# One decoder layer on one core: a side branch's page fetches moved to ScalarE's queue, row-group products for the new states, and VectorE adding the second FFN product from PSUM

## The diff under test

Three things are changed. The side branch's loads (page table, positions, cmp_w1 and the pages) are issued from ScalarE's stream, where `fetch` stands ahead of the first chunk and behind a chunk's first side step, in place of SyncE's stream between the stages. The second product of the FFN is added to x by VectorE straight from the bank, in place of a copy by ScalarE and an addition by GpSimd; GpSimd still adds up the 16 tiles for the mean, in `add_up`, after the last chunk. The new states are made from products over 32 rows (four sequences each) that alternate between rows 0 to 31 and 32 to 63 and between banks 4 and 5; a group waits for all states of the group before it.

```diff
--- before.py
+++ after.py
@@ -102,7 +102,7 @@
     c[:, K_NEW + 16:K_NEW + 32] = own
     c[:, K_NEW + 32:K_NEW + 48] = np.where(n < NC, 0.0, NEG)
     for b in range(NB):
-        c[b * TS:(b + 1) * TS, K_SEQ + b] = 1.0
+        c[b * TS:(b + 1) * TS, K_SEQ + b % 4] = 1.0
     return c
 
 
@@ -405,35 +405,35 @@
                                            "pos_placed"))
         self.bias_taken, self.cleared = L.sem("blocks_bias_taken"), L.sem("blocks_cleared")
 
-    def load_w1(self, sp, n):
+    def load_w1(self, act, n):
         L = self.L
         if n:
-            sp.wait_ge(self.hidden, 1)
-        sp.dma_start(self.w1, L.A["cmp_w1"][0, n].rearrange("(l p) m -> p l m", p=P)).then_inc(self.w_in, 16)
-
-    def sync(self, sp, h):
+            act.wait_ge(self.hidden, 1)
+        act.dma_start(self.w1, L.A["cmp_w1"][0, n].rearrange("(l p) m -> p l m", p=P)).then_inc(self.w_in, 16)
+
+    def fetch(self, act, h):
 
         L = self.L
         if h == 0:
-            sp.dma_start(L.table[:], L.A["page_table"].rearrange("b p -> (b p)").unsqueeze(0)
-                         ).then_inc(self.table_in, 16)
-            sp.dma_start(self.pos, L.A["cmp_pos"][0].rearrange("s (l a) d -> (s l) (a d)", a=2)
-                         ).then_inc(self.pos_in, 16)
-            sp.wait_ge(self.table_in, 16)
+            act.dma_start(L.table[:], L.A["page_table"].rearrange("b p -> (b p)").unsqueeze(0)
+                          ).then_inc(self.table_in, 16)
+            act.dma_start(self.pos, L.A["cmp_pos"][0].rearrange("s (l a) d -> (s l) (a d)", a=2)
+                          ).then_inc(self.pos_in, 16)
+            act.wait_ge(self.table_in, 16)
         if h == 1:
-            self.load_w1(sp, 0)
+            self.load_w1(act, 0)
         if h == 5:
-            self.load_w1(sp, 1)
+            self.load_w1(act, 1)
         for j in (2 * h, 2 * h + 1):
             n, b = j // NB, j % NB
             if j >= 4:
-                sp.wait_ge(self.turned, j - 3)
+                act.wait_ge(self.turned, j - 3)
             for g in range(NPG):
-                page = sp.value_load(L.table[0:1, b * NPG + g:b * NPG + g + 1], min_val=0,
+                page = act.value_load(L.table[0:1, b * NPG + g:b * NPG + g + 1], min_val=0,
                                      max_val=L.A["cache_cmp_kv"].shape[1] - 1)
                 src = L.A["cache_cmp_kv"][0, bass.ds(page, 1), :, n].rearrange("o (m a) k d -> (o m) a k d", a=2)
                 for r in range(2):
-                    sp.dma_start(self.rows[j % 4][g * 64:(g + 1) * 64, :, r], src[:, r]
+                    act.dma_start(self.rows[j % 4][g * 64:(g + 1) * 64, :, r], src[:, r]
                                  ).then_inc(self.rows_in[j % 4], 16)
 
     def tensor(self, pe, h):
@@ -511,13 +511,12 @@
     nc = L.nc
     wi = L.A[w_in][0].rearrange("(k p) n -> p k n", p=P)
     wo = L.A[w_out][0].rearrange("(c k p) n -> p (c k) n", p=P, k=FC)
-    q0, own0, y0, h0, sums0 = L.q, L.q_own, L.y, L.h, L.sums
+    q0, own0, h0, sums0 = L.q, L.q_own, L.h, L.sums
     per = FC + KD // 2
     hh = L.at(name + "_hh", M_HH, [P, FC, T], F32R)
     hl = L.at(name + "_hl", M_HL, [P, FC, T], F32R)
 
     gate, up, hid = (L.proj[:, i] for i in range(3))
-    part = [L.proj[:, 3 + a] for a in range(2)]
     product, hi_done = L.sem(name + "_product"), L.sem(name + "_hidden_hi")
     with nc.Block() as block:
         @block.sync
@@ -529,12 +528,8 @@
 
             before.sync(sp, lambda a: load_unit(L, sp, q0, a, wi[:, :, a * D_FF:a * D_FF + P], KD))
             for c in range(CH):
-                if side:
-                    side.sync(sp, 2 * c)
                 with sp.Fori(0 if c else 1, FC) as f:
                     load_in(c, f)
-                if side:
-                    side.sync(sp, 2 * c + 1)
                 with sp.Fori(0, KD // 2) as n:
                     for a in range(2):
                         load_unit(L, sp, n + (c * per + (FC + q0)), a,
@@ -543,13 +538,27 @@
 
         @block.vector
         def _(dve):
+            def take(n, q, a):
+
+                dve.wait_ge(L.multiplied[a], q + 2)
+                x = L.xT[:, bass.ds(n * 2 + a, 1), :]
+                dve.scalar_tensor_tensor(out=x, in0=L.bank[a][:, 0:T].rearrange("p (o t) -> p o t", o=1), scalar=0.5,
+                                         in1=x, op0=ALU.mult, op1=ALU.add).then_inc(L.taken[a], 1)
+
             before.vector(dve, lambda a: split_unit(L, dve, q0, a, L.loaded, 16, own0, KD))
             for c in range(CH):
-                with dve.Fori(0 if c else 1, FC) as f:
+                with dve.Fori(1, FC) as f:
                     split_pair(L, dve, f + (c * per + q0), L.loaded, 16, f + (c * per + own0), KD)
-                with dve.Fori(0, KD // 2) as n:
-                    split_pair(L, dve, n + (c * per + (FC + q0)), L.loaded, 16,
-                               n + (c * per + (FC + own0)), FC)
+                q, own = c * per + FC + q0, c * per + FC + own0
+                split_pair(L, dve, q, L.loaded, 16, own, FC)
+                with dve.Fori(1, KD // 2) as n:
+                    for a in range(2):
+                        take(n - 1, n + (q - 1), a)
+                        split_unit(L, dve, n + q, a, L.loaded, 16, n + own, FC)
+                for a in range(2):
+                    take(KD // 2 - 1, q + KD // 2 - 1, a)
+                    if c < CH - 1:
+                        split_unit(L, dve, q + KD // 2, a, L.loaded, 16, own + KD // 2, KD)
 
         @block.tensor
         def _(pe):
@@ -583,6 +592,8 @@
         @block.scalar
         def _(act):
             before.scalar(act)
+            if side:
+                side.fetch(act, 0)
             for c in range(CH):
                 with act.Fori(0, FC) as f:
                     act.wait_ge(L.multiplied[0], f + (c * per + (q0 + 2)))
@@ -592,9 +603,9 @@
                     act.activation(up, L.bank[1][:, 0:T], ACT.Copy).then_inc(L.taken[1], 1)
                 if side:
                     side.scalar(act, 2 * c)
-                with act.Fori(0, KD // 2) as n:
-                    take_parts(L, act, part, n + (c * per + (FC + q0)), n + (c * (KD // 2) + y0), 0.5)
-                if side:
+                    side.fetch(act, 2 * c + 1)
+                    if c < CH - 1:
+                        side.fetch(act, 2 * c + 2)
                     side.scalar(act, 2 * c + 1)
 
         @block.gpsimd
@@ -613,14 +624,9 @@
                                        ALU.subtract).then_inc(L.hidden_made, 1)
                 if side and c == 0:
                     side.gpsimd(pool)
-                if c < CH - 1:
-                    with pool.Fori(0, KD // 2) as n:
-                        add_parts(L, pool, part, n + (c * per + (FC + q0)), n)
-                    continue
-                add_last_parts(L, pool, part, c * per + FC + q0, c * (KD // 2) + y0, sums0)
+            add_up(L, pool, (CH - 1) * per + FC + q0, sums0)
     L.q += CH * per
     L.q_own += CH * per
-    L.y += CH * KD // 2
     L.h += FT
     L.sums += 1 + KD
 
@@ -653,6 +659,16 @@
             pool.wait_ge(L.added[a], y + n + 2)
             pool.wait_ge(L.sum_added, sums0 + 2 * n + a + 1)
             pool.tensor_tensor(L.total, L.total, x, ALU.add).then_inc(L.sum_added, 1)
+
+
+def add_up(L, pool, q, sums0):
+
+    pool.memset(L.total, 0.0).then_inc(L.sum_added, 1)
+    for n in range(KD // 2):
+        for a in range(2):
+            pool.wait_ge(L.taken[a], q + n + 2)
+            pool.wait_ge(L.sum_added, sums0 + 2 * n + a + 1)
+            pool.tensor_tensor(L.total, L.total, L.xT[:, 2 * n + a], ALU.add).then_inc(L.sum_added, 1)
 
 
 def rsqrt_steps(L, act, dve, var, work, done, n0, part, eps):
@@ -880,7 +896,8 @@
     v_gla_s = at("v_samples", M_DE, [P, GH * DV])
     sq = at("gla_sq", M_DE + 4096, [P, 2, T])
     st = [at(f"state{i}", (M_QL, M_ROPE)[i], [P, NB, DV]) for i in range(2)]
-    k_one = [at(f"k_one{i}", (M_QL + 8192, M_GW2)[i], [P, 4, P]) for i in range(2)]
+
+    k_one = [at(f"k_one{i}", (M_QL + 8192, M_GW2)[i], [P, 2, P]) for i in range(2)]
     s_prompt = at("s_prompt", M_B, [P, GH, DV])
     cmp_w1 = flat[:, T_GR * T:T_GR * T + 2048].rearrange("p (l m) -> p l m", m=P)
     R = [flat[:, T_GV * T + 1536 + 512 * n:T_GV * T + 1536 + 512 * (n + 1)].rearrange("p (j i k) -> p j i k", j=8, i=16)
@@ -1086,10 +1103,9 @@
                                   ).then_inc(spare_free[a], 1)
 
             def state(h, half):
+                dve.wait_ge(st_mult, 4 * h + 2 * half + 2)
                 for i in range(4):
-                    b = 4 * half + i
-                    if i % 2 == 0:
-                        dve.wait_ge(st_mult, 4 * h + 2 * half + i // 2 + 1)
+                    b = 4 * (i // 2) + 2 * half + i % 2
                     dve.wait_ge(st_in[h % 2], 16 * (h // 2 + 1))
                     dve.wait_ge(o_ready, h + 1)
                     dve.scalar_tensor_tensor(out=st[h % 2][:, b], in0=st[h % 2][:, b],
@@ -1304,8 +1320,8 @@
```

(20 more changed lines are left out.)

## The program it belongs to

```python
def swiglu(x, w_in, w_out):                      # D_MODEL 2048, D_FF 5632
    gate, up = jnp.split(x @ w_in, 2, axis=-1)
    return (jax.nn.silu(gate) * up) @ w_out

# compressed rows of the cache, per page table: blocks of 32 rows, stride 16
blocks = rows[:, idx] + pos_emb[:, None, :]
flat = blocks.transpose(0, 1, 3, 2, 4).reshape(B, n_cmp, KV, CMP_LEN * HD)
k_cmp = jax.nn.gelu(flat @ w1) @ w2              # and the same for V

# linear attention: the state that each sequence ends with
S_new = exp(b_last)[..., None] * S + einsum('bhjk,bhjv->bhkv', ki * exp(b_last - b), vi)

x = layer_norm(ALPHA * x + 0.5 * swiglu(x, w_ffn1_in, w_ffn1_out), ln_g[0], ln_b[0])
m = token_mixing(x, ...)                         # linear attention | sparse attention
x = layer_norm(ALPHA * x + m, ln_g[1], ln_b[1])
x = layer_norm(ALPHA * x + 0.5 * swiglu(x, w_ffn2_in, w_ffn2_out), ln_g[2], ln_b[2])
```

## Where the time went without the edit

| | us |
|---|---|
| median of 3 executions | 2755.27 (2752.42 to 2757.04) |
| profiled execution, its own time | 2759.28 |
| profiled execution, span | 2757.5 |
| TensorE (PE) busy | 2674.1 (97%) |
| VectorE (DVE) busy | 1592.5 (58%) |
| GpSimd (POOL) busy | 791.3 (29%) |
| ScalarE (ACT) busy | 463.8 (17%) |
| mean granted TensorE clock | 0.975 |

### Its profile

One profiled execution on the slowest core, in us unless ns is written; L12 is line 12 of the kernel. 1 busy time (PEld: TensorE's weight loads), 2 busy tenths in 40 slices (PEclk: granted clock), 3 DMA queues, 4 the chain that ended last, 5 costly groups with the idle time before them and its releaser, 6 DMA issues. The chain is left out here.

```text
span 2757.5 us, 45114 instructions
## 1 busy us (share of the span) xinstructions
PE 2674.1 (97%) x17707; PEld 2571.3 (93%) x17707; DVE 1592.5 (58%) x1659; ACT 463.8 (17%) x1099; POOL 791.3 (29%) x629
## 2 busy tenths in 40 slices
PE   8999999999999999999998999899999999999997
PEld 7999999899999979999985888799999999999996
DVE  4555555455645575765439556755555565565555
ACT  2111001111100132220114452211100000000003
POOL 1331332233123522641116000233223223322352
PEclk9999999999999999999995999999999999999998
DMA  7556555555555435466433312355455555455542
GB/s 205 151 157 163 141 151 140 134 149 161 155 153 147 139 89 150 127 159 183 139 116 102 93 47 85 107 137 147 136 162 148 140 164 145 136 155 159 148 131 79
DMA packets 736197, 381.07 MB, mean 138 GB/s; under 512 B 66338, under 2 KB 730786, under 8 KB 735858
## 3 DMA queue, kind: packets, MB, share of 16 engines
q1 hardware_dynamic: 735842, 378.60, 50.4%
q10 hardware_dynamic: 272, 1.36, 0.2%
HBM read 370.60 MB, written 13.38 MB: 139 GB/s over the span
## 5 line engine op out<-in xcount | busy, mean ns | idle before, releaser
L340 PE MATMUL bank<-xh_before,wh_before 128*128 128x320 f32 x1408 | 438.3, 311 | 8.6 <-DVE wl_before L376 6.5
L342 PE MATMUL bank<-xh_before,wl_before 128*128 128x320 f32 x1408 | 437.3, 311 | 0.0
L341 PE MATMUL bank<-xl_before,wh_before 128*128 128x320 f32 x1408 | 437.3, 311 | 0.0
L340 PE MATMUL bank<-xh_after,wh_after 128*128 128x320 f32 x1376 | 426.0, 310 | 3.3 <-DVE wl_after L376 3.3
L342 PE MATMUL bank<-xh_after,wl_after 128*128 128x320 f32 x1376 | 425.9, 310 | 0.0
L341 PE MATMUL bank<-xl_after,wh_after 128*128 128x320 f32 x1376 | 425.8, 309 | 0.0
L374 DVE CAST wh_before<-raw 128x2048 fp32r<-128x2048 f32 (+1 forms) x152 | 165.2, 1087 | 430.4 <-PE bank L342 387.9
L374 DVE CAST wh_after<-raw 128x2048 fp32r<-128x2048 f32 (+1 forms) x152 | 165.9, 1091 | 389.2 <-PE bank L342 387.9
L607 POOL TENSOR_TENSOR proj<-proj 128x320 f32<-128x320 f32 x88 | 125.1, 1422 | 846.6 <-ACT proj L592 846.6
L376 DVE TENSOR_TENSOR wl_after<-raw,wh_after 128x2048 fp32r<-128x2048 f32 (+1 forms) x152 | 364.4, 2397 | 5.2
L376 DVE TENSOR_TENSOR wl_before<-raw,wh_before 128x2048 fp32r<-128x2048 f32 (+1 forms) x152 | 362.4, 2384 | 5.2
(11 more groups left out here) (281 smaller groups left out, 4961.3 us busy)
## 6 DMA issues: line engine op xcount, KB each, us to landing
raw<-in_w_ffn_in SPq DMA_DIRECT2D x176, 1024.0 KB, 5.9
raw<-in_w_ffn_out SPq DMA_DIRECT2D x128, 704.0 KB, 4.8
half_raw<-in_w_in SPq DMA_DIRECT2D x72, 512.0 KB, 4.0
half_raw<-in_w_in SPq DMA_DIRECT2D x32, 256.0 KB, 3.7
out_raw<-in_w_out SPq DMA_DIRECT2D x16, 512.0 KB, 4.0
out_raw<-in_w_out SPq DMA_DIRECT2D x64, 128.0 KB, 2.9
proj<-in_cache_cmp_kv SPq DMA_DIRECT2D x64, 64.0 KB, 2.5
state<-in_state_gla SPq DMA_DIRECT2D x4, 1024.0 KB, 6.0
```

Source lines behind the costliest of these rows:

```text
L340: pe.matmul(out, L.wh[a][:, w], hi[:, k], start=(k == 0), stop=False)
L341: pe.matmul(out, L.wh[a][:, w], lo[:, k], start=False, stop=False)
L342: last = pe.matmul(out, L.wl[a][:, w], hi[:, k], start=False, stop=(k == nk - 1))
```

## Forecast, written ahead of the run

TensorE was taken to bound the kernel, busy for 2674.1 of 2757.5 us. The terms 14 - 6.5 - 5 - 0.9 summed to about +2 us, or 2757 us, no measurable change; range 2749 to 2766.

## On the chip

About level: a run takes 0.27% less time than it did.

| | before | after |
|---|---|---|
| median of 13 executions, us | 2758.31 (2752.42 to 2762.45) | 2751.82 (2746.76 to 2755.90) |
| ratio, 95% interval | | 0.9973 (0.9965 to 0.9981) |
| profiled execution, span | 2757.5 | 2754.1 |
| mean granted TensorE clock | 0.975 | 0.972 |
| TensorE busy | 2674.1 | 2666.7 |

The changed kernel is 0.27% faster, by the ratio 7.4 us (5.2 to 9.7). The two profiled executions differ by 3.4 us only: the one of after is among its slower ones. Its executions at a mean clock of 0.975 have spans of 2745.0 to 2750.1, the two at 0.972 have 2753.5 and 2754.1. So sums of a few us have to be read from places in the trace, not from one total.

What follows compares the result with a forecast made beforehand.

Steps and rivals of the forecast that it cites:

- The first fetch holds up the first Silu: Start: ScalarE's first fetch ahead of the first Silu makes TensorE start 12.3 us later, plus 1.5 for the clock; together +14.
- The 3.6 us for the table and the first page number: Start: time taken between the page table's issue and landing and the first page number, 6.1 before behind the constants.
- the eight issues: Start: eight page issues in ScalarE's stream ahead of the first Silu, put at 8.7 us.
- the 1.5 us for the clock: Start: TensorE's lower clock behind the new gap costs about 1.5 us, by a stretch at 0.67 for 5 us.
- The stage borders: TensorE's 6.5 us of waits for wl_before in two places, one behind 10.85 us of page issues, both go: -6.5.
- The new states: States' products, 64 instructions in 17.8 us: if 32-row products in two row groups overlap, taken as -5; later wait hidden.
- The 8.9 named as the most: New states: up to 8.9 us of the products' 17.8 goes if the two row groups overlap.
- VectorE's addition: Second product's addition on VectorE stays hidden; only GpSimd's last addition of 0.86 us at 2718.05 leaves the path: -0.9.

## Afterwards

### Why the prediction was wrong

The prediction was 2 us slower, 2757 us, with no measurable change as the likeliest outcome. The kernel became 0.27% faster, about 7.4 us (5.2 to 9.7). The main cause of the gain is the new states' products: two row groups of 32 rows run side by side in TensorE, so eight instructions take 1.13 us where they took 1.99, and with that part alone undone the kernel took 1.0006 (0.9995 to 1.0017) times the time of before, so that the whole gain was gone. The two stage borders, where TensorE no longer waits for split weights since SyncE fetches no pages there, give more still, 10.15 us, but the same move of the fetches costs 13.56 us at the start. The step that failed is the size of two terms: the borders, where the lower clock behind the waits was left out (-6.5 forecast, -10.15 found), and the states' overlap (-5 forecast, -6.9 found).

Step by step:

- **The first fetch holds up the first Silu: +14 forecast, 13.56 found.** Right in the mechanism, and in the size partly by luck. TensorE's wait before the first refilled bank grew from 2.08 to 14.37 us and ended 11.98 us later than before; some 3.5 us of work behind it ran at half clock, which cost 1.58 us more. Two parts of the forecast had no ground. The 3.6 us for the table and the first page number was taken without a measured row (4.17 us in the trace), and the eight issues took 8.12 us instead of 8.7, so that two misses cancelled. And the 1.5 us for the clock was read from a stretch at 0.67 that was said to follow the 10.5 us wait ahead of the second FFN, but follows a wait of 3.29 us. Behind the 10.5 us wait itself about 6 us of work ran at the lower clock, which would have made about 3 us. With the first fetch alone put back on SyncE the kernel took 2739.70 us, 0.9926 of before, and nothing was lost elsewhere.
- **The stage borders: -6.5 forecast, -10.15 found.** This step failed in size, and it moved the sum most. The sum took the two waits of 3.1 and 3.5 us as they stand among the waits. But behind each of them TensorE worked some 3.4 us at clock 0.5, which costs 1.7 us more: 3.09 + 1.7 and 3.46 + 1.7 make about 10, and the traces have 4.89 and 5.26. The prediction charged the lower clock to the gap that the change makes and left it out at the two gaps that it removes, although the row it charged by stood behind a gap of their length. That these waits went because of the moved fetches is shown: with the fetches on ScalarE, VectorE's addition and the old states none was left, and with the addition alone they were 2.45 and 2.78 us. It also put one of them in the wrong place, behind the page issues at 162 us, where no wait stands; they were where the second and the fourth chunk begin, at 265.86 and 754.46.
- **The new states: -5 forecast for an overlap that might or might not come.** It came in every group, and the term was 1.9 us too small. At full clock the eight groups give 8 x (1.99 - 1.13) = 6.9 us. The 8.9 named as the most was half of 17.8 us, in which two of the eight groups ran partly at the lower clock; eight groups at full clock take 15.9. The rest to a halving is the first step of 0.32 us and the last instruction's own length, which each group keeps. No wait came up for the four states.
- **VectorE's addition: -0.9 forecast.** Right in the last addition: TensorE's wait ahead of FFN 2's mean fell from 2.70 to 1.82 us. Alone, this part made the kernel 0.9989 (0.9978 to 1.0000) of before, with a little relief at the borders from a subtraction that fell from 2141 to 1782 ns. In the whole change that relief is inside the 10.15 us.

With the sizes found the same sum is 13.6 - 10.2 - 6.9 - 0.9, or 4.4 us faster. That is short of the measured 7.4 by 3 us, and by 0.8 us of the interval's near end. Where this rest lies is open. The undone states' part was worth 9 us (4 to 14) by the ratios, which holds both 6.9 and the missing 3. Stretches of lower clock between 1300 and 1600 us fell differently from one execution to the next, and with a mean clock of 0.972 instead of 0.975 the same kernel's span was about 5 us longer, so one pair of traces can't settle it. The terms without the start's add up to 18.0 us faster. The kernel with the first fetch alone back on SyncE has just these, and was 20.4 us faster than before (15.4 to 25.4); the forecast sizes of the same terms, 12.4 in all, lie outside.

On overlap, the Trainium skill's page "TensorE: Matmul & The Clock Gate", section "Part 3: Packing small matmuls — row/col tiling", says that small products can be put at tile positions of the array so that several run at once. This case agrees, with two starts 7 ns apart and 1.13 instead of 1.99 us for a group. The same section says that matmuls start in program order; here the measurement decides: with four instructions of one row group ahead in the program, the other row group's first one still started 13 ns behind the first, and the last of those four started 0.75 us behind it.

On the fetches, the Trainium skill's page "Trainium Kernel Development and Optimization", section "Key Constraints", says that loads issued from several queues share the same DMA engines, and that another queue saves only the sequencer's time for the issue. The traces agree on the issue: eight page issues took 8.70 us on SyncE and 8.12 us on ScalarE, and what moved was whose work stood behind them. Whether the loads share the DMA engines no run here tests.

### What to carry to other kernels

Moving loads to another engine's queue moves the time of their issue (here about 1 us for each page load) into that engine's stream: it is free where the engine idles, as between the stages here, and costs its whole length where the bottleneck waits for that engine's next result. When a gap of TensorE is priced, added or removed, look at the granted clock of the stretch behind it as well, and check in the timeline that this stretch does follow that gap; gaps of 3.1 and 3.5 us were worth 4.9 and 5.3 us here. Products over 64 rows that mask half of them away can be cut into two row groups that run at once.

### What the runs showed of the hardware

- Two float32 products over 32 rows each, in different row groups and different banks, start 7 ns apart, and each row group keeps 0.216 us between its successive instructions, as 64-row products do; the first step is 0.32 us in both. The order within eight instructions did not matter: 1.14 us with the groups one after the other, 1.13 us in turn.
- VectorE's subtraction of 128x1408 took about 2.18 us with an operation of GpSimd beside it and 1.63 us without; a single one of 1.63 us had one too. 59 of 64 had one while GpSimd added the parts (2141 ns on average), and 18 of 64 once that was gone (1782 ns).
- After gaps of 2.45, 3.09, 3.29, 3.46 and 3.64 us TensorE's clock stood at 0.5 for some 3.4 us of work, after the 14.37 us gap for about 3.5, and after a 10.52 us gap for about 6. After gaps of 2.08 and 2.78 us it stayed full. The length of the gap alone does not tell the price.
